# A decoder block on one core: ScalarE writes the residual into the sum banks, and three pieces of the expert phase change their place

## The chip, the cores and the metric

The kernel runs on 1 core of one Trainium2 chip. The metric is the device time of one launch in microseconds. Three runs of the kernel before gave 415.92, 416.0 and 416.49 us, a median of 416.0 us.

## The reference, cut to what matters

256 tokens of width 1024 go through a mixer and through a mixture of experts, all in float32:

```python
alpha = (2.0 * DEPTH) ** 0.25                       # DEPTH = 1
mix = hybrid_mixer(x, w_in, conv_w, w_out_conv, w_out_attn, w_o, slopes)
x = layer_norm(alpha * x + mix, ln1_g, ln1_b)       # x1
ffn = hierarchical_moe(x, w_router_group, w_router_expert, w_gate, w_up, w_down)
x = layer_norm(alpha * x + ffn, ln2_g, ln2_b)
```

The mixer multiplies x by `w_in` (1024 x 5120), makes a gated short convolution and attention with 8 heads out of the columns, sends each through an output matrix, gates the two with sigmoids and multiplies the sum by `w_o`. The router picks, for each token, one of 4 groups and 2 of the 8 experts in it. Each of the 32 experts has `w_gate` and `w_up` (1024 x 256) and `w_down` (256 x 1024): 3 MB an expert, 96 MB in all.

## The kernel before, in words

Each engine has its own program; semaphores tie them together. SyncE (SP) only issues DMAs, in the order in which they are written, and each is held behind the waits ahead of it.

**Mixer.** The weights come in pairs of units (a unit is 1024 x 128 columns, 0.5 MB). For each unit ScalarE makes the high word `wh` (L592), VectorE the low word `wl` (L752), and TensorE multiplies in three passes: high by high, high by low, low by high (`product`, L1073). There are four slots of `wh`/`wl`, so ScalarE may make unit n+4 once TensorE is through with unit n. The first 28 units are unrolled (`for n in range(U0)`, L1137); the rest goes in a loop of three turns over eight units (L1202) and a last part. In a turn, two units give the branches of the convolution and attention (`branches`, L1176), four give gates, and two of `w_o` add into the four sum banks 0 to 3 (`merge`, L1183). Ahead of the last unrolled unit, `seed(False)` (L1147) writes alpha times x into these banks: a matmul of `alpha_i`, the identity times alpha, by each half row of `x1` (L1081). So the banks hold alpha\*x+mix when the last `merge` ends.

**Router.** VectorE scales the router's columns by the norm's gain and offset into `wr` (`scale_router`, L807, at unit 8), 72 columns in 8 chunks. Between the last branches and the last two merges TensorE sums them over the 1024 rows with a matrix of ones, 8 matmuls into bank 4 (L1217 to L1219). Then come the transposes of the sum, the logits (L1237), four matmuls with zeros that clear banks 0 to 3 (L1250), `stay_warm(WARM_ROUTE)` (14 matmuls of the identity by itself whose result nobody reads, L1125), the wait for VectorE's choice of experts (`routed`), five small matmuls for the ranks (L1256 to L1260), and `gather` (L1269), which collects the tokens of four experts, a "quad".

**Experts.** Eight quads, counted here from quad one to quad eight. Each (`quad`, L1290) multiplies by gate and up matrices (L1314), transposes, multiplies by the down matrices in three pieces of the columns (`down`, L1346), scatters into the sum banks (L1355) and gathers the tokens for the next quad. The gate and up matrices have two buffers, the down matrices one, and SP loads into them as they come free (L443 to L482): after quad one's up product the four up matrices of quad three (L456), then, after quad one's down products (`y_ps`, L457), quad two's fourth down matrix and quad three's first three. The last quad waits for each of its matrices by itself, with `stay_warm(WARM_LAST)` behind the waits for its first three up matrices (L1306), 4 matmuls each, and its down matrices come in 12 smaller loads, by pieces (L482). The bank of its up product is waited for expert by expert:

```python
                                for e in range(QE):
                                    pe.wait_ge(last_gu_in[part][e], 16)
                                    if part and e < QE - 1:
                                        stay_warm(WARM_LAST)
```

GpSimd (POOL) makes `x1n`, the first norm's output, meanwhile (L555, L556). Between quad seven and quad eight `seed(True)` (L1377) adds alpha\*x1n into the sum banks, eight matmul instructions. VectorE, ScalarE and GpSimd then do the second norm and SP stores the output.

Of the kernel before, what the change touches and what calls it, by code (L numbers as in the profile page):

```python
# [66 lines left out]
WARM_LAST = 4  # L67
WARM_ROUTE = 14
# [3 lines left out]
def hybrid_block(nc, x, w_in, conv_w, w_out_conv, w_out_attn, w_o, ln1_g, ln1_b,  # L72
# [18 lines left out]
    with ctx:  # L91
# [179 lines left out]
        zl_done = sem("zl_done")  # L271
        sig_done = sem("sig_done")
# [79 lines left out]
        def _(sp):  # L352
# [103 lines left out]
            load_gu(0, 2, parts=[1])  # L456
            sp.wait_ge(y_ps, NY * over)  # L457
            for e in range(NE_EARLY, QE):
                load_dn_one(1, e)
            for e in range(NE_EARLY):  # L460
                load_dn_one(2, e)
# [119 lines left out]
        def _(act):  # L581
# [89 lines left out]
            gates()  # L671
            with act.Fori(0, JP - 1) as j:
                for i in range(UPJ):
                    high(U0 + i + NSPL, j)
                    if i in (1, 2):
                        y_high(j, i - 1)
                    if i == 5:
                        act.wait_ge(unit_done, UPJ * j + U0 + 6)
                        gates()
# [59 lines left out]
        def _(dve):  # L739
# [67 lines left out]
            def scale_router():  # L807
# [8 lines left out]
                ins.then_inc(wrb_done, 1)  # L816
# [241 lines left out]
        def _(pe):  # L1058
# [18 lines left out]
            def seed(over_zeros):  # L1077

                for t in range(TT):
                    for h in range(2):  # L1080
                        mm = pe.matmul(bank[2 * t + h][:, :], alpha_i[:, :],  # L1081
                                       (x1n if over_zeros else x1)[:, t, h * HALF:(h + 1) * HALF],
                                       start=not over_zeros, stop=True, skip_group_check=True)
                        if over_zeros:
                            mm.then_inc(added, 1)
# [51 lines left out]
            for n in range(U0):  # L1137
# [5 lines left out]
                if n == U0 - 1:  # L1143
# [3 lines left out]
                    seed(False)  # L1147
# [54 lines left out]
            with pe.Fori(0, JP - 1) as j:  # L1202
# [3 lines left out]
                for i in range(2, 6):  # L1206
# [3 lines left out]
                            xh, xl).then_inc(unit_done, 1)  # L1210
                for m in range(2):
# [5 lines left out]
            for k in range(KC):  # L1217
                mm = pe.matmul(bank[4][:, 0:2 * NL], ones[:, :], wr[:, k, :],
                               start=(k == 0), stop=(k == KC - 1))  # L1219
            mm.then_inc(bias_ps, 1)  # L1220
# [28 lines left out]
            for b in range(2 * TT):  # L1249
                pe.matmul(bank[b][:, :], zeros_b[:, :],  # L1250
                          zeros_b[:, :].unsqueeze(1).to_broadcast([P, HALF // P, P]),
                          start=True, stop=True, skip_group_check=True)
# [120 lines left out]
            for q in range(NQ):  # L1373
                begin = quad(q, begin, q % 2, q // 2 + 1, q == NQ - 1)
                if q == NQ - 2:
                    pe.wait_ge(x1_done, X1_PARTS)
                    seed(True)  # L1377
# [24 lines left out]
```

## Time and profile before

| | |
|---|---|
| median of three runs | 416.0 us (415.92 to 416.49) |
| the profiled execution | 415.13 us |
| its span, first to last instruction | 413.4 us |
| TensorE busy | 373.6 us (90%) |
| VectorE, ScalarE, GpSimd busy | 166.4, 135.6, 33.3 us |
| mean granted TensorE clock | 0.963 of full speed |
| HBM read | 131.25 MB |

The profiled execution took 1.7 us more than its span, which is what lies around the first and the last instruction, and 0.9 us less than the median. PE is TensorE's matmuls and PEld its weight loads, DVE is VectorE, ACT ScalarE, SPq the DMA queue of SyncE. An fp32 matmul shows as two instructions.

### The profile page before, as it was taken

How to read it: one execution, taken by the hardware profiler on the slowest of the kernel's cores; microseconds unless marked ns; L12 is line 12 of the kernel's file. 1: busy time of each engine (PE TensorE's matmuls, PEld its weight loads, DVE VectorE, ACT ScalarE, POOL GpSimd, SP SyncE). 2: the span in 40 equal slices, each digit the busy share in tenths (PEclk: the TensorE clock that was granted, in tenths of full speed). 3: DMA queues.
4: the chain of work that ended last, by engine and by line, in shares of the span. 5: the costliest groups of instructions: out<-in, count | busy, mean ns of one | idle time of the engine just before them, and what ended most of it. 6: DMA issues, size and time to landing. Idle time of an engine off the chain costs nothing.

```text
span 413.4 us, 8388 instructions
## 1 busy us (share of the span) xinstructions
PE 373.6 (90%) x3461; PEld 302.3 (73%) x3461; DVE 166.4 (40%) x334; ACT 135.6 (33%) x235; POOL 33.3 (8%) x46
## 2 busy tenths in 40 slices
PE   7899899999999999999799999968797398499993
PEld 7899898889899999999767676744565156257653
DVE  2653667777264645554640212191202002012026
ACT  3553455734445444425523131301213013011010
POOL 7000000000000000001000002393000000000004
PEclk9999999999999999999999999998899599599998
DMA  8789884766568676699869999999999999999932
GB/s 275 204 316 371 278 291 153 269 219 205 188 203 298 184 253 186 212 412 426 364 230 423 419 420 422 419 419 418 423 420 420 422 419 421 420 421 419 380 104 101
DMA packets 51956, 132.78 MB, mean 321 GB/s; under 512 B 2978, under 2 KB 37810, under 8 KB 40660
## 3 DMA queue, kind: packets, MB, share of 16 engines
q1 hardware_dynamic: 51620, 132.14, 83.7%
q8 instruction: 25, 0.41, 0.4%
q0 software_dynamic: 304, 0.17, 0.3%
q14 instruction: 7, 0.06, 0.0%
HBM read 131.25 MB, written 1.05 MB: 320 GB/s over the span
## 4 chain that ended last, share of the span: by engine, by line
PE 66%; DMA 13%; DVE 9%; SPq 7%; ACT 3%; issue 2%; POOL 0%; DVEq 0%; ACTq 0%; POOLq 0%
PE bank L1073 25%; DMA gu<-in_w_up 13%; PE bank L1314 11%; PE bank L1192 5%; PE bank L1346 5%; SPq L375 5%; PE bank L1125 4%; PE bank L1269 4%; PE bank L1355 3%; PE bank L1169 3%; DVE wl L752 2%; PE bank L1081 2%; ACT wh L592 1%; SPq L380 1%; PE bank L1237 1%
## 5 line engine op out<-in xcount | busy, mean ns | idle before, releaser
L752 DVE TENSOR_TENSOR wl<-raw,wh 128x1024 fp32r<-128x1024 f32 x54 | 65.9, 1224 | 65.8 <-ACT wh L592 65.5
L1073 PE MATMUL bank<-xh,wh 128*128 128x256 f32 x288 | 82.8, 287 | 1.5 <-DVE wl L798 1.5
L1073 PE MATMUL bank<-xl,wh 128*128 128x256 f32 x288 | 81.5, 283 | 0.0
L1073 PE MATMUL bank<-xh,wl 128*128 128x256 f32 x288 | 81.4, 283 | 0.0
L1314 PE MATMUL bank<-gu,xg 128*32 128x256 f32 x1024 | 63.2, 408 | 19.6 <-DMA gu<-in_w_up 19.6
L592 ACT ACTIVATE wh<-raw 128x1024 fp32r<-128x1024 f32 x54 | 56.7, 1056 | 61.8 <-PE bank L1073 34.4
L1314 PEld LDWEIGHTS bank<-gu,xg 128*32 128x32 f32 x1024 | 34.4, 117 | 46.0 <-issue 27.1
L1073 PEld LDWEIGHTS bank<-xh,wh 128*128 128x128 f32 x288 | 55.2, 192 | 4.1 <-issue 2.0
L1073 PEld LDWEIGHTS bank<-xl,wh 128*128 128x128 f32 x288 | 55.2, 192 | 0.2 <-issue 0.2
L1073 PEld LDWEIGHTS bank<-xh,wl 128*128 128x128 f32 x288 | 55.2, 192 | 0.0
L1269 PE MATMUL bank<-pick,x1p 128*128 128x128 f32 x288 | 33.7, 275 | 1.3 <-DVE pick L957 1.3
L1269 PEld LDWEIGHTS bank<-pick,x1p 128*128 128x128 f32 x288 | 33.5, 192 | 1.7 <-DVE rounds_f L951 1.3
L984 DVE TENSOR_SCALAR xg<-bank,gcol,bcol 128x128 f32<-128x128 f32 x32 | 10.9, 404 | 55.2 <-PE bank L1269 55.2
L1346 PE MATMUL bank<-dn,hT 128*32 128x256 f32 (+1 forms) x348 | 30.1, 461 | 0.0
L1355 PE MATMUL bank<-ys,put 128*128 128x256 f32 (+1 forms) x96 | 30.0, 460 | 0.0
L1125 PE MATMUL bank<-ident 128*128 128x128 f32 x196 | 27.7, 293 | 1.9 <-POOL ident L508 1.9
L1125 PEld LDWEIGHTS bank<-ident 128*128 128x128 f32 x196 | 25.9, 208 | 2.4 <-POOL ident L508 1.8
L1355 PEld LDWEIGHTS bank<-ys,put 128*128 128x128 f32 x96 | 17.5, 190 | 12.1 <-issue 10.5
L705 ACT ACTIVATE xg<-bank,bcol,gcol 128x128 f32<-128x128 f32 x32 | 12.1, 457 | 38.4 <-PE bank L1269 38.4
L1346 PEld LDWEIGHTS bank<-dn,hT 128*32 128x32 f32 x348 | 11.4, 111 | 14.2 <-issue 9.9
L711 ACT ACTIVATE sg<-bank 128x256 f32<-128x256 f32 x8 | 3.1, 384 | 48.9 <-PE bank L1314 48.8
L1015 DVE TENSOR_TENSOR hs<-sg,bank 128x256 f32<-128x256 f32 x8 | 3.4, 419 | 38.2 <-ACT sg L711 38.2
(205 smaller groups left out, 469.6 us busy)
## 6 DMA issues: line engine op xcount, KB each, us to landing
gu<-in_w_up SPq DMA_DIRECT2D x32, 1024.0 KB, 23.4
gu<-in_w_gate SPq DMA_DIRECT2D x28, 1024.0 KB, 18.8
dn<-in_w_down SPq DMA_DIRECT2D x25, 1024.0 KB, 16.2
raw<-in_w_in SPq DMA_DIRECT2D x40, 512.0 KB, 4.7
raw<-in_w_o SPq DMA_DIRECT2D x8, 512.0 KB, 4.6
gu<-in_w_gate SPq DMA_DIRECT2D x8, 512.0 KB, 7.7
raw<-in_w_out_conv SPq DMA_DIRECT2D x4, 512.0 KB, 3.6
raw<-in_w_out_attn SPq DMA_DIRECT2D x4, 512.0 KB, 4.6
```

Of the source, the lines that this page charges most:

```text
L375: sp.dma_start(gu[h][:, e, c, :, :], (wg_v, wu_v)[c][:, bass.ds(q * QE + e, 1), :, :]).then_inc(gu_in[h], 16)
L592: act.activation(wh[:, s, :].rearrange("p (k c) -> p k c", k=KC), raw[:, pair % NRAW, :].rearrange("p (k c) -> p k c", k=KC) [:, :, n % 2 ...
L705: act.activation(xg[:, k, :], bank[4][:, k * P:(k + 1) * P], ACT.Identity, scale=gcol[:, k:k + 1], bias=bcol[:, k:k + 1]).then_inc(xg_a, 1)
L752: dve.tensor_tensor(wl[:, s, :].rearrange("p (k c) -> p k c", k=KC), raw[:, pair % NRAW, :].rearrange("p (k c) -> p k c", k=KC) [:, :, n % ...
L1073: mm = pe.matmul(dst, w[:, k, :], v[:, i, :], start=(i == 0 and w is h and v is high_in), stop=(i == len(ks) - 1 and w is l))
L1125: pe.matmul(bank[b][:, 0:P], ident[:, :], ident[:, :], start=True, stop=True)
L1169: mm = pe.matmul(dst, v[:, k, t * P:(t + 1) * P], w[:, s:s + 2, ws], start=(k == 0 and v is xh and w is wh), stop=(k == KC - 1 and v is xl))
L1192: mm = pe.matmul(bank[2 * t + h][:, :], v[:, m, t * P:(t + 1) * P], w[:, s, h * HALF:(h + 1) * HALF], start=False, stop=True, skip_group_c ...
L1269: mm = pe.matmul(bank[4 + k // 4][:, (k % 4) * P:(k % 4 + 1) * P], x1p[:, t, k, :], pick[:, t, :, :].rearrange("p e s -> p (e s)"), start= ...
L1314: mm = pe.matmul(bank[6 - part][g, 0:DE], xg[:, k, g], w[:, e, part, k, :], start=(k == 0), stop=(k == KC - 1), skip_group_check=True)
L1346: mm = pe.matmul(bank[b][g, 0:hi - lo], hT[:, j, g], dn_of(q, e)[:, j, lo:hi], start=(j == 0), stop=(j == FC - 1))
L1355: pe.matmul(bank[2 * t + lo // HALF][:, lo % HALF:lo % HALF + hi - lo], put[:, t * P:(t + 1) * P], ys[:, lo:hi], start=False, stop=True, s ...
```

## The change

Five edits. (1) `seed(False)` goes: TensorE clears the four sum banks with bf16 zeros at that place, and ScalarE then writes alpha\*x into them, four instructions behind the first sigmoids; TensorE waits for them (`seeded`) before each merge of the loop. (2) VectorE sums the router's columns over the chunks, and TensorE's sum over the rows is one matmul in place of eight. (3) SP issues quad two's fourth down matrix ahead of the last two up matrices of quad three; for this its wait for `y_ps` stands behind two up loads and not four. (4) alpha\*x1n is added behind quad five and not behind quad seven. (5) Matmuls that nobody reads: 2 and not 4 at each of three places in the last quad, 10 and not 14 in the routing.

```diff
-WARM_LAST = 4
-WARM_ROUTE = 14
+WARM_LAST = 2
+WARM_ROUTE = 10
...
             sp.wait_ge(gu_ps, over)
-            load_gu(0, 2, parts=[1])
+            load_gu(0, 2, [0, 1], parts=[1])
             sp.wait_ge(y_ps, NY * over)
             for e in range(NE_EARLY, QE):
                 load_dn_one(1, e)
+            load_gu(0, 2, [2, 3], parts=[1])
             for e in range(NE_EARLY):
                 load_dn_one(2, e)
...
             act.wait_ge(unit_done, U0)
             gates()
+            act.wait_ge(sums_zeroed, 1)
+            for t in range(TT):
+                for h in range(2):
+                    act.activation(bank[2 * t + h][:, :], x1[:, t, h * HALF:(h + 1) * HALF], ACT.Copy,
+                                   scale=ALPHA).then_inc(seeded, 1)
...
-                ins.then_inc(wrb_done, 1)
+                link(ins)
+                dve.tensor_reduce(rsum_b[:, :], wr[:, :, :].rearrange("p k c -> p c k"), AX.X,
+                                  ALU.add).then_inc(wrb_done, 1)
...
-                    seed(False)
+                    zero_sums().then_inc(sums_zeroed, 1)
...
+                pe.wait_ge(seeded, 2 * TT)
                 for m in range(2):
                     merge(j, m, 6)
...
-            for k in range(KC):
-                mm = pe.matmul(bank[4][:, 0:2 * NL], ones[:, :], wr[:, k, :],
-                               start=(k == 0), stop=(k == KC - 1))
-            mm.then_inc(bias_ps, 1)
+            pe.matmul(bank[4][:, 0:2 * NL], ones[:, :], rsum_b[:, :], start=True, stop=True).then_inc(bias_ps, 1)
...
-                if q == NQ - 2:
+                if q == 4:
                     pe.wait_ge(x1_done, X1_PARTS)
-                    seed(True)
+                    add_residual()
```

`zero_sums()` is the four matmuls with zeros that stood at L1249 to L1252 (it is called there too), and `add_residual()` is what `seed(True)` did.

## Rows read from the trace of the kernel before

**Rows 1.** The page's 40 slices of 10.3 us: granted clock and DMA rate

```profile
PEclk9999999999999999999999999998899599599998
...
GB/s 275 204 316 371 278 291 153 269 219 205 188 203 298 184 253 186 212 412 426 364 230 423 419 420 422 419 419 418 423 420 420 422 419 421 420 421 419 380 104 101
```

**Rows 2.** The chain that ended last, in the mixer: start us, us, what

```profile
103.70 3.43 PE bank L1081 x8
107.13 20.15 PE bank L1073 x168
...
183.98 1.74 PE bank L1218 x16
```

**Rows 3.** Timeline (start us, us) behind the last branches, VectorE and TensorE

```profile
185.08 0.99 DVE L862 TENSOR_TENSOR yl<-yt,yh 128x256 fp32r<-128x256 f32 x2
...
185.64 0.47 PE L1192 MATMUL bank<-wh,yh 128*128 128x512 f32 x1
```

**Rows 4.** Timeline of TensorE in the routing (brackets: idle before, releaser)

```profile
196.55 1.03 PE L1250 MATMUL bank<-zeros_b 128*128 128x512 bf16 x4
...
197.42 3.29 PE L1125 MATMUL bank<-ident 128*128 128x128 f32 x28
...
201.57 0.19 PE L1256 MATMUL bank<-chosen,before 128*128 128x32 bf16 x1 [0.86 <-DVE chosen L942]
...
203.12 3.81 PE L1269 MATMUL bank<-pick,x1p 128*128 128x128 f32 x32 [1.25 <-DVE pick L957]
```

**Rows 5.** Timeline of ScalarE, the split behind the first sigmoids

```profile
113.38 1.06 ACT L592 ACTIVATE wh<-raw 128x1024 fp32r<-128x1024 f32 x1
```

**Rows 6.** Groups by line: busy us, mean ns of one, idle before

```profile
L772 DVE TENSOR_REDUCE nmax<-sc 128x1 f32<-128x256 f32 x8 | 3.3, 410 | 0.0
...
L687 ACT ACTIVATE x<-bank 128x512 f32<-128x512 f32 x4 | 2.4, 598 | 4.0 <-PE bank L1192 3.8
```

**Rows 7.** Timeline of VectorE, the first instruction behind the router's columns

```profile
41.73 2.44 DVE L752 TENSOR_TENSOR wl<-raw,wh 128x1024 fp32r<-128x1024 f32 x2 [3.45 <-ACT wh L592]
```

**Rows 8.** Timeline of SyncE's issues: the down matrices behind quad one

```profile
219.78 1.78 SPq L380 DMA_DIRECT2D dn<-in_w_down  x4
```

**Rows 9.** Tile view: the last gate load of quad three, and its time to landing

```profile
L454 SPq DMA_DIRECT2D gu<-in_w_gate x1: 435/435/435, 212.4 to 212.4; - x1
...
DMA to landing us min/median/max: 11.5/11.5/11.5
```

**Rows 10.** Timeline of TensorE: the first product of quads five and six

```profile
296.11 4.23 PE L1314 MATMUL bank<-gu,xg 128*32 128x256 f32 x48 [2.32 <-DMA gu<-in_w_up]
...
327.41 4.07 PE L1314 MATMUL bank<-gu,xg 128*32 128x256 f32 x36 [9.55 <-DMA gu<-in_w_up]
```

**Rows 11.** Timeline of GpSimd: the end of its work on x1n

```profile
275.35 3.82 POOL L556 TENSOR_TENSOR x1n<-x1n,lnb 128x1024 f32<-128x1024 f32 x1
```

**Rows 12.** The chain that ended last: quad five's products, then quad seven's end and quad eight

```profile
296.11 8.80 PE bank L1314 x128
...
379.71 3.44 PE bank L1081 x8
...
386.74 2.88 PE bank L1125 x24
389.61 3.59 PE bank L1314 x64
...
395.37 2.72 PE bank L1346 x32
```

**Rows 13.** Tile view: quad eight's last up load, and its time to landing

```profile
L397 SPq DMA_DIRECT2D gu<-in_w_up x1: 6294/6294/6294, 356.9 to 356.9; - x1
...
DMA to landing us min/median/max: 30.0/30.0/30.0
```

**Rows 14.** Tile view: quad eight's last down load of the second piece, time to landing

```profile
L392 SPq DMA_DIRECT2D dn<-in_w_down x1: 2263/2263/2263, 385.4 to 385.4; - x1
...
DMA to landing us min/median/max: 9.8/9.8/9.8
```

More of the change, by code:

```diff
@@ L271, in hybrid_block @@
         zl_done = sem("zl_done")
+        sums_zeroed = sem("sums_zeroed")
+        seeded = sem("seeded")
         sig_done = sem("sig_done")
@@ L1075, in product, with zero_sums, add_residual @@
                 return mm
-            def seed(over_zeros):
+            def zero_sums():
+                for b in range(2 * TT):
+                    mm = pe.matmul(bank[b][:, :], zeros_b[:, :],
+                                   zeros_b[:, :].unsqueeze(1).to_broadcast([P, HALF // P, P]),
+                                   start=True, stop=True, skip_group_check=True)
+                return mm
+            def add_residual():
                 for t in range(TT):
                     for h in range(2):
[L1081 to L1085, printed above, removed]
+                        pe.matmul(bank[2 * t + h][:, :], alpha_i[:, :], x1n[:, t, h * HALF:(h + 1) * HALF],
+                                  start=False, stop=True, skip_group_check=True).then_inc(added, 1)
             def attention(i):
@@ L1248, in _ @@
             pe.wait_ge(moment_done, TT)
[L1249 to L1252, printed above, removed]
+            zero_sums()
             stay_warm(WARM_ROUTE)
```

## The prediction, made before the kernel was built

> **What bounds the kernel now.** I read the page's slices first [rows 1]. From about 217 us to 382 us the DMA engines move 419 to 423 GB/s without a break, and the granted clock dips in the same stretch, because TensorE waits for weights there. So there are three sections. Up to about 209 us TensorE and, in the routing, VectorE set the pace. From there to quad seven the transfers do: the stream is full, and what matters is only when it starts. From quad seven on, the reader must ask again which comes last, TensorE or a landing.
>
> Next comes the chain that ended last. In the mixer it is TensorE alone, and the seeding of the sum banks stands in it [rows 2]. In the experts it changes between landings and TensorE, and in quad eight it is TensorE from one end to the other: the addition of alpha\*x1n, the matmuls that nobody reads, the up product, the down products [rows 12]. Then I asked for single transfers of quad eight, since a chain that runs over TensorE does not say how soon the next cause would take over [rows 13, 14].
>
> **Seed by ScalarE.** TensorE loses 3.43 us in the chain [rows 2]. It gains four bf16 matmuls with zeros; the same four stand in the routing at 196.55, and the next instruction starts at 197.42 [rows 4], so they cost 0.87 us. Gain on the path: 3.43 - 0.87 = 2.56 us.
>
> ScalarE gains four 128x512 instructions. No row shows one that writes to PSUM. The nearest rows are a copy of that size out of PSUM, 0.60 us, and half of a 128x1024 split, 0.53 us [rows 5, 6]; as upper end I take a whole split, 1.06 us. I take 0.60, the same size and function, so 2.4 us in all (2.1 to 4.2). They are queued ahead of the split of the loop's unit 33 (counted from one), which starts at 113.38 now. Seven units take 20.15 us, so one takes 2.88 us [rows 2]; TensorE begins that unit four units after the unit that starts at 107.13 plus 2.88, at 121.5. The split (1.06) and the low word (some 1.23 on VectorE) would be done at 113.4 + 2.4 + 1.06 + 1.23 = 118.1, all of it 2.56 earlier in the new kernel together with TensorE. There are 3.4 us to spare, and 1.6 us at the upper end. The wait for `seeded` comes two units later still. Behind ScalarE a transfer of `w_out` starts up to 2.4 us later, with more than six us until TensorE needs it. Cost nothing.
>
> **Router columns.** The eight matmuls take 1.74 us [rows 2], one takes some 0.22. But the merge behind them also needs VectorE's `yl`. That instruction starts at 185.08 and the two of them take 0.99, so the first ends at about 185.57, and TensorE starts the merge's matmuls at 185.64 [rows 3]. The wait takes the place of the matmuls: gain 0 to 0.1 us, I take 0. VectorE's sum of 576 elements a partition is, by 0.41 us for 256 [rows 6], about 0.9 us; behind it VectorE sits idle for 3.45 us [rows 7]. Cost nothing, and strided reading at twice that price would change nothing.
>
> **The order of the loads.** Quad two's fourth down matrix lands one or two matrices earlier, quad three's last two up matrices 2.5 us later. TensorE waits some 0.2 us for the first today; in a section that the stream paces this buys nothing. The danger is a hole: two up matrices are now held until SP's wait for `y_ps` at 219.78 [rows 8]. The last gate load, ahead of them all, lands only at 212.4 + 11.5 = 223.9 [rows 9]. So the queue doesn't run dry. Gain and cost nothing.
>
> **Addition behind quad five.** The 3.44 us go from the end of quad seven [rows 12] to a place where TensorE is idle for 9.55 us, ahead of quad six [rows 10]; 6.1 us of it are left. `x1n` is done at 279.2 [rows 11], some 39 us before. Cost nothing there, 3.44 gained behind quad seven.
>
> **Fewer idle matmuls.** In the routing they end 0.86 us before TensorE is let go [rows 4]; VectorE is the path. Four fewer gain nothing and make that idle time longer, which is a rival below. In quad eight 24 instructions become 12: 1.44 us off TensorE [rows 12].
>
> **What takes over in quad eight.** All times here are of the old frame; the stream starts 2.56 us earlier in the new one and so does everything behind it. TensorE alone would gain 3.44 + 1.44 = 4.88 us. It would be through with the gate product and the 12 instructions at 386.74 - 3.44 + 1.44 = 384.7. The last up matrix lands at 356.9 + 30.0 = 386.9 [rows 13]. The up product therefore starts at 386.9 and not at 389.6: gain 2.7. The down products would start at 392.7. The second piece comes 1.75 us behind (two thirds of 2.72, less what is pipelined), at 394.4, but its last matrix lands at 385.4 + 9.8 = 395.2 [rows 14]. In the kernel before it begins near 397.1. So the tail gains about 1.85 us, with 4.88 (no landing is late) and 0 (landings move to where TensorE was) as its ends.
>
> **Sum.** 2.56 + 0 + 0 + 1.85 = 4.4 us. The profiled execution took 415.13 us, so the sum gives 410.7 in its frame; it stood 0.9 us under the median of 416.0, and off the median it is 411.6 us, which I forecast.
>
> **Rivals.**
> *The clock falls in the routing.* TensorE's low-activity time there is 0.86 + 1.25 us, with five tiny matmuls between, and the clock stays at 2.4 GHz [rows 1, 4]. Four matmuls fewer (eight instructions of 3.29 / 28 us) make it 3.05 us. Against it: nothing in this stretch fell so far. For it: at quad five TensorE was idle for only 2.32 us [rows 10], and its products then took 8.80 us [rows 12] where twice the 3.59 of quad eight's half is 7.18, with the clock at half. The price is that difference, 1.6 us, up to 3.8 if all of the gather runs at 1.2 GHz. It gives about 413.3 us. The Trainium skill, "TensorE: Matmul & The Clock Gate", section "HAM oscillation — how this bites in real kernels", speaks against this edit: idle gaps between bursts make the gate throttle again, and each burst then starts cold; by it the shorter filler is a loss, by the rows of the routing alone it is nothing.
> *The stream doesn't move.* If transfers between 175 and 209 us, at 412 and 426 GB/s in two slices [rows 1], set the start of the expert stream, the 2.56 us are lost in a wait: 414.2 us. Against it, the slice at 207 to 217 us shows 230 GB/s: the stream waits for TensorE there.
> *Quad eight follows TensorE.* Landings come earlier than I hold them; 4.88 in place of 1.85: 408.6 us.
> *Quad eight gains nothing,* since the down matrices land last whatever TensorE does: 413.4 us.
> *A hole in the stream, slower.* SP's moved wait keeps two up matrices back from 214 to 219.8 us. If the transfers ahead were done by then, the stream would stand still for up to 5.8 us and all behind it would be that much later: 411.6 + 5.8 = 417.4. It decides from 4.4 us of standstill, that is if the queue were empty by 215.4. Against it stands the landing at 223.9.
>
> **How the numbers follow.** Forecast 0.45; clock in the routing 0.22; quad eight by TensorE 0.09; quad eight nothing 0.11; the stream unmoved 0.06; hole 0.03; the rest 0.04 is for mixtures near no change. A measurement of this kernel tells 0.2%, 0.8 us, from no change. All cases but the hole and part of the rest are faster by more: 0.94, 0.03, 0.03. The range takes in the forecast with both smaller losses, up to 413.9, and half of the way to the case of TensorE alone, down to 409.7.
>
> **What would show it.** Right: L1081 gone from the mixer and four bf16 matmuls of 0.87 us there; no wait of TensorE for ScalarE's copies; a wait of about 1.3 us of TensorE for `yl` before the last merges; the 20 slices of full DMA rate starting 2.6 us earlier; the addition at about 315 us with idle time behind it; in quad eight, waits of TensorE for the last up matrix (2 us) and for the second piece of the down matrices (0.8 us). Wrong: a clock of a half between 199 and 205 us; a slice of DMA rate under 400 between 214 and 225 us; no waits in quad eight; ScalarE's four copies over 1.4 us each.

## The result, and the profile after

The changed kernel took 413.61 us (median of 20 runs) beside 416.49 us of the kernel before (20 runs); the ratio is 0.9938, with a 95% interval of 0.9917 to 0.9958. So it is faster, by some 2.6 us (1.7 to 3.5), where 4.4 us were forecast. Two later sets of 12 runs gave 0.995 (0.9918 to 0.9982) and 0.994 (0.9907 to 0.9973). The ratios leave out slow runs, one of 471.6 us before and two after (418.6 and 2036.5 us). The profiled execution took 414.01 us with a span of 412.0 us, against 413.4 us before. The other executions of one kernel spread over 1.5 to 6 us from set to set, so one trace can show where time goes, and only medians say how much.

**The mixer.** The chain that ended last, of the changed kernel (start us, us, what), answers to [rows 2]:

```profile
104.56 0.88 PE bank L1090 x4
105.44 20.15 PE bank L1083 x168
...
183.47 0.35 DVE yl L872
183.95 5.73 PE bank L1207 x24
```

L1081's 3.43 us are gone and the four matmuls with zeros take 0.88 us; 0.87 was forecast. No wait of TensorE for ScalarE's writes shows. The row with x168 starts at 105.44 us here. Over all traces with the seed by TensorE it starts at 107.57 us on average (6 traces, 106.19 to 108.69), with ScalarE's at 104.59 (14 traces, 103.47 to 105.61): the gain is there, 3.0 us by these means, 2.56 by the forecast. In this pair of traces it is 1.69 us (107.13 and 105.44), of which 1.37 reach quad one.

ScalarE's and VectorE's new instructions, and TensorE at the last merge, in timelines of the changed kernel:

```profile
111.68 2.16 ACT L678 ACTIVATE bank<-x 128x512 f32<-128x512 f32 x4
```

```profile
39.17 1.25 DVE L825 TENSOR_REDUCE rsum_b<-wr 128x72 f32<-128x576 f32 x1
42.59 2.44 DVE L760 TENSOR_TENSOR wl<-raw,wh 128x1024 fp32r<-128x1024 f32 x2 [2.17 <-ACT wh L595]
```

```profile
182.12 0.33 PE L1233 MATMUL bank<-rsum_b,ones 128*128 128x72 f32 x2
183.95 0.47 PE L1207 MATMUL bank<-wh,yh 128*128 128x512 f32 x1 [1.50 <-DVE yl L872]
```

ScalarE's write to PSUM takes 0.54 us each (0.60 taken), VectorE's sum 1.25 us (0.9 taken) with 2.17 us of idle time behind it that were 3.45 [rows 7]. The wait for `yl` is 1.50 us and takes the place of seven matmuls, as forecast.

**The routing.** Timeline of TensorE, answering to [rows 4]:

```profile
195.17 1.90 PE L1090 MATMUL bank<-zeros_b 128*128 128x512 bf16 x4
196.86 2.92 PE L1140 MATMUL bank<-ident 128*128 128x128 f32 x20
200.21 0.19 PE L1266 MATMUL bank<-chosen,before 128*128 128x32 bf16 x1 [0.43 <-DVE chosen L952]
...
201.75 3.81 PE L1279 MATMUL bank<-pick,x1p 128*128 128x128 f32 x32 [1.25 <-DVE pick L967]
```

The gather takes 3.81 us in this trace as before. The zeros take 1.90 us in place of 1.03, at a granted clock of 0.50 where it was 1.00, but TensorE still waits for VectorE behind them (0.43 us where it was 0.86).

**The stream.** Here the forecast goes wrong. SP's issues in a timeline, first of the kernel before, then of the changed one:

```profile
208.85 4.00 SPq L454 DMA_DIRECT2D gu<-in_w_gate  x8
214.03 1.87 SPq L375 DMA_DIRECT2D gu<-in_w_up  x4
```

```profile
207.48 6.31 SPq L456 DMA_DIRECT2D gu<-in_w_gate  x8
213.84 1.19 SPq L377 DMA_DIRECT2D gu<-in_w_up  x2
```

The first request comes 1.37 us earlier, the last of the eight halves of quad three's gate matrices later than before. Busy time by windows of 2 us, from 2 us behind the start of quad one; as its start I take the end of the gather, 206.93 and 205.56 us, 0.07 us behind the start of its first product. The columns are TensorE's matmuls, its weight loads, VectorE, ScalarE and GpSimd, each with its number of instructions; the last columns are the granted clock, the DMA share and GB/s. Before:

```profile
208.93:210.93 2.00, 2.00 (x44) 1.19 (x40) 1.22 (x7) 0.59 (x1) 0.00 (x0) 1.00 0.56 133
210.93:212.93 2.00, 2.00 (x45) 1.18 (x37) 0.82 (x3) 1.08 (x2) 0.00 (x0) 1.00 0.90 328
212.93:214.93 2.00, 2.00 (x29) 1.42 (x22) 0.42 (x1) 0.39 (x1) 0.00 (x0) 1.00 0.93 270
214.93:216.93 2.00, 2.00 (x19) 1.30 (x21) 0.00 (x0) 0.39 (x1) 0.00 (x0) 1.00 1.01 414
```

After:

```profile
207.56:209.56 2.00, 2.00 (x44) 1.20 (x40) 1.22 (x7) 0.59 (x1) 0.00 (x0) 1.00 0.53 150
209.56:211.56 2.00, 2.00 (x45) 1.17 (x37) 0.83 (x3) 1.08 (x2) 0.00 (x0) 1.00 0.86 266
211.56:213.56 2.00, 2.00 (x29) 1.42 (x22) 0.42 (x1) 0.39 (x1) 0.00 (x0) 1.00 0.96 219
213.56:215.56 2.00, 2.00 (x19) 1.31 (x22) 0.00 (x0) 0.39 (x1) 0.00 (x0) 1.00 0.97 363
```

TensorE does the same in both, but fewer bytes come: 266, 219 and 363 GB/s in place of 328, 270 and 414. From there on both move 420 GB/s. The sign of error that the forecast had named, a rate under 400 GB/s between 214 and 225 us, is there: 363 up to 215.56 us. The tile view of the last up load of quad eight in the changed kernel, answering to [rows 13]:

```profile
L399 SPq DMA_DIRECT2D gu<-in_w_up x1: 6298/6298/6298, 356.0 to 356.0; - x1
...
DMA to landing us min/median/max: 31.1/31.1/31.1
```

It lands at 387.1 us; before it was 386.9, with quad one started 1.37 us later. I call the time from the start of quad one's products to this landing the **lag**: 386.9 - 206.93 = 180.0 us before, 387.1 - 205.56 = 181.5 us after (each good to 0.1 us). It is 1.5 us longer, which eats up the 1.37 us of these two traces. Two parts of it can be read from the rates. In the first 16 us of quad one 303 GB/s came before and 277 after, that is 0.42 MB less, and at 420 GB/s this is 1.0 us. And up to the landing some 73.6 MB came before and 73.9 MB after (409 and 407 GB/s over 180.0 and 181.6 us): more of the later transfers had gone ahead of it. Why they do isn't shown.

**Quad eight.** Timeline of TensorE of the changed kernel, answering to [rows 12]:

```profile
384.64 0.71 PE L1140 MATMUL bank<-ident 128*128 128x128 f32 x4 [0.88 <-DMA gu<-in_w_up]
387.15 3.66 PE L1324 MATMUL bank<-gu,xg 128*32 128x256 f32 x64 [1.80 <-DMA gu<-in_w_up]
...
395.63 1.07 PE L1356 MATMUL bank<-dn,hT 128*32 128x256 f32 x16 [0.79 <-DMA dn<-in_w_down]
```

The two waits are the forecast ones: 1.80 us for the last up matrix (2 forecast) and 0.79 us for the second piece (0.8 forecast). From that up landing to the end of the span it takes 24.9 us, where it took 26.5: 1.6 us off this part. The addition has moved to where it hides; what follows it still waits for a transfer:

```profile
318.19 3.60 PE L1099 MATMUL bank<-x1n,alpha_i 128*128 128x512 f32 x8
326.45 4.07 PE L1324 MATMUL bank<-gu,xg 128*32 128x256 f32 x36 [4.66 <-DMA gu<-in_w_up]
```

### The profile page after: what moved, and what is told of

It reads as the page before. It is cut to its first block, busy times and chain, and to the rows that moved or that the text cites. A ratio compares the mean times of both kernels' runs of the same rounds, so it can differ in the third digit from the quotient of the medians.

```text
span 412.0 us, 8317 instructions
## 1 busy us (share of the span) xinstructions
PE 370.3 (90%) x3423; PEld 298.4 (72%) x3423; DVE 166.6 (40%) x335; ACT 137.5 (33%) x239; POOL 33.4 (8%) x46
## 4 chain that ended last, share of the span: by engine, by line
PE 53%; DMA 21%; DVE 10%; SPq 10%; ACT 3%; issue 2%; POOL 0%; DVEq 0%; ACTq 0%; POOLq 0%
PE bank L1083 23%; DMA gu<-in_w_up 13%; PE bank L1324 8%; DMA dn<-in_w_down 7%; PE bank L1207 5%; SPq L377 5%; PE bank L1356 5%; SPq L394 3%; PE bank L1184 3%; PE bank L1140 2%; DVE wl L760 2%; PE bank L1279 2%; PE bank L1365 2%; DMA raw<-in_w_in 1%; ACT wh L595 1%
## 5 line engine op out<-in xcount | busy, mean ns | idle before, releaser
L1140 PE MATMUL bank<-ident 128*128 128x128 f32 x176 | 26.3, 299 | 2.7 <-POOL ident L511 1.9
L1140 PEld LDWEIGHTS bank<-ident 128*128 128x128 f32 x176 | 24.3, 213 | 3.7 <-POOL ident L511 1.9
L1356 PEld LDWEIGHTS bank<-dn,hT 128*32 128x32 f32 x348 | 11.6, 112 | 17.0 <-issue 10.6
L1033 DVE COPY ys<-bank 128x256 f32<-128x256 f32 x8 | 3.4, 425 | 39.1 <-PE bank L1356 39.1
L728 ACT ACTIVATE ys<-bank 128x512 f32<-128x512 f32 (+1 forms) x16 | 7.8, 491 | 32.8 <-PE bank L1356 32.8
```

Source lines behind the costliest of these rows:

```text
L1140: pe.matmul(bank[b][:, 0:P], ident[:, :], ident[:, :], start=True, stop=True)
L1356: mm = pe.matmul(bank[b][g, 0:hi - lo], hT[:, j, g], dn_of(q, e)[:, j, lo:hi], start=(j == 0), stop=(j == FC - 1))
```

## The experiments

Theory A is the forecast's: the terms add, and a start earlier by x makes the end earlier by x. Theory B: part of an earlier start is given back in the first 14 us of the stream. Theory C came last: a packet of an instruction queue falls on the first requests for halves.

### One part alone, and both kernels again

```diff
 # seed_only: the kernel before, with the seed by ScalarE alone
 # tail_only: the kernel before, with the addition behind quad five and
-WARM_LAST = 4
+WARM_LAST = 2
```

> The changed kernel again, as the anchor of this batch. Theory A (the two terms of the forecast add up, 2.56 us from the mixer and 1.85 us from quad eight): 4.4 us faster than the kernel before, a ratio of 0.989. Theory B (the mixer's gain is lost for the most part between quad one and the start of the full transfer stream, quad eight's is whole): 2 to 3 us faster, ratio about 0.994. In this one trace both show waits of TensorE in quad eight, about 1.8 us for the last up matrix and 0.8 us for the second piece of the down matrices; B shows the last up matrix landing no more than 1 us earlier than at 386.9 us, A 2 to 3 us earlier.

> The kernel before again, for a second trace of it: how far the start of quad one, the landing of quad seven's last up matrix (357.0 us in the first trace) and that of quad eight's (386.9) move from run to run without any change. Theory A needs them to repeat within 0.5 us; if they move by over 1 us between two executions of one kernel, single traces can't carry the difference between A and B.

> The kernel before with edit 1 alone (zeros by TensorE, ScalarE writes alpha*x). Theory A: 2.56 us faster, ratio 0.994, and every landing from quad three on 2.5 us earlier. Theory B: the merges end 2.5 us earlier, but the landings of quads five to eight at most 1 us earlier; the time 0.5 to 1 us faster, ratio 0.998. Quad eight is bound by TensorE in both, with no wait for a landing over 0.5 us.

> The kernel before with edit 4 and the part of edit 5 in quad eight alone: alpha*x1n behind quad five, 2 and not 4 idle matmuls at three places. Both theories: 1.85 us faster, ratio 0.9955, with TensorE waiting about 2 us for the last up matrix and about 0.8 us for the second piece of the down matrices; were quad eight paced by TensorE alone it would be 4.9 us, ratio 0.988.

Measured: after_again 414.45 us (ratio 0.995, 0.9918 to 0.9982); before_again 416.0 (0.9999, 0.9973 to 1.0026); seed_only 413.61 (0.9938, 0.9912 to 0.9963); tail_only 414.41 (0.997, 0.9942 to 0.9997). By the medians each part alone is worth 1.2 to 2.6 us and the two together 2.1 to 2.6, where their sum would be 3.8. The intervals are too wide to show a difference from that sum, let alone which part shrinks: seed_only alone gives the whole 2.56 us that were forecast for it. What speaks for Theory B is the traces. The lag is 180.0 us in before_again and 179.9 in tail_only, and 182.3 in after_again and 183.2 in seed_only. But one trace doesn't stand for a median: in seed_only's the last up matrix lands at 387.4 us, no earlier than before, and the span is 413.0 us, 0.4 less than before, while its median is 2.4 us lower than that of before_again. Quad eight hides some of a longer lag there, since the kernel before has 2.7 us to spare at this landing (it lands at 386.9 and the product starts at 389.6), and the changed kernel has none. The rest of this gap stays open.

### A later start, whole matrices, and two edits undone

```diff
 # start_late: the changed kernel
             gather(0)
+            stay_warm(22)
```

```diff
 # gate_whole: the changed kernel
-            for i in range(2):
-                ks = slice(i * KHALF, (i + 1) * KHALF)
-                sp.wait_ge(gate_ps[i], over)
-                for e in range(QE):
-                    sp.dma_start(gu0[:, e, 0, ks, :], wg_v[:, 2 * QE + e, ks, :]).then_inc(gate2_in, 16)
+            sp.wait_ge(gate_ps[1], over)
+            for e in range(QE):
+                sp.dma_start(gu0[:, e, 0, :, :], wg_v[:, 2 * QE + e, :, :]).then_inc(gate2_in, 16)
...
-                            pe.wait_ge(gate2_in, 16 * QE * 2)
+                            pe.wait_ge(gate2_in, 16 * QE)
```

```diff
 # order_old: the changed kernel
-            load_gu(0, 2, [0, 1], parts=[1])
+            load_gu(0, 2, parts=[1])
...
-            load_gu(0, 2, [2, 3], parts=[1])
```

```diff
 # warmroute14: the changed kernel
-WARM_ROUTE = 10
+WARM_ROUTE = 14
```

> The changed kernel with 22 idle matmuls (some 2.6 us at the price of the idle ones in the rows) between the gather of the routing and quad one. Nothing ahead of quad one moves; quad one, and with it the first request for quad three's gate matrices, comes 2.6 us later. It takes the earlier start away and leaves every other part of the change in. Theory A (each microsecond of the start is a microsecond of the end): 2.6 us slower than the changed kernel, about 416.2 us, that is 0.999 of the kernel before. Theory B (an earlier start is mostly given back, since the first 14 us of the stream then move less): at most 1 us slower, the 12 us behind the start move 3.8 MB or more in place of 3.4 to 3.6, and the last up matrix lands within 0.8 us of 387.1.

> The changed kernel, with quad three's four gate matrices requested whole, in four transfers of 1 MB once both halves of the gate product are through, instead of in eight halves of 512 KB, the first four of them 1.8 us earlier. In the traces so far the stream moves 200 to 290 GB/s in the 8 us in which the halves travel and 420 GB/s with whole matrices. Theory A (the stream loses by its start, and the start is what counts): the request comes 1.8 us later, the end about 1.8 us later, 415.4 us. Theory B in one form (the halves themselves are the slow part of the ramp, through their packets of half the size): the 12 us from the start of quad one plus 2 move 3.6 MB or more in spite of the later request, the last up matrix lands up to 1.5 us earlier, and the kernel is as fast or up to 1.5 us faster. Theory B in its other form (the ramp is slow whatever is asked for, since TensorE, ScalarE and the queue start together): the rate in the window falls to some 250 GB/s and the kernel is 1 to 2 us slower.

> The changed kernel with the old order of the loads (all four up matrices of quad three ahead of the fourth down matrix of quad two). Theory A: no difference over 0.3 us, since the section is paced by the stream and the queue never runs dry; TensorE waits 1.5 to 2.5 us for the fourth down matrix of quad two, as in the two kernels with one part alone, and makes it good by quad seven. A rival (the new order causes part of the lost microseconds): 0.5 to 1.5 us faster than the changed kernel, with a last up matrix that lands as much earlier. Other rival (the moved load is worth something): up to 1 us slower.

> The changed kernel with 14 idle matmuls in the routing instead of 10. Theory A: no difference over 0.3 us; the gather takes 3.8 us in some executions and 5.4 in others with either count, as one trace of each kernel showed. The rival (the shorter filler lets the clock fall in more executions): up to 1.6 us faster in the median, with a gather of 3.8 us and a granted clock near 1 from 200 to 205 us.

start_late: 417.31 us (1.0026, 1.0 to 1.0052). I had mis-sized the edit: 22 idle matmuls are 44 instructions and took 5.08 us, not 2.6. By the ratios of the same set (0.9943 and 0.993 for its two near copies, below) it is 3.7 us slower than they are, for a start 5.1 us later. Its lag is 180.2 us, as in the kernel before, while its two near copies have 181.9 and 182.3. So the extra matmuls put the lag right, and 1.4 us of 5.1 come back (1.9 by the lags). The 1.4 is as large as the intervals allow for chance; the lags are the firmer part.

gate_whole: 412.91 us (6 runs; 0.9921, 0.9891 to 0.9951), lag 180.3 us, though it asks for the first gate byte 1.7 us later. The median can't be told from that of the changed kernel. Its windows (from 4 us behind the start of quad one) show why the lag is shorter:

```profile
207.96:209.96 2.00, 2.00 (x45) 1.18 (x36) 0.82 (x3) 1.09 (x2) 0.00 (x0) 1.00 0.73 139
209.96:211.96 2.00, 2.00 (x29) 1.42 (x22) 0.42 (x1) 0.38 (x1) 0.00 (x0) 1.00 1.02 430
211.96:213.96 2.00, 2.00 (x19) 1.31 (x22) 0.00 (x0) 0.39 (x1) 0.00 (x0) 1.00 1.01 426
```

The stream is full 2.4 us behind the request (207.61 us); with halves it takes 6 us before the change and 8 or more after it. The Trainium skill, "DMA: Bandwidth & Descriptors", section "Measured (HBM→SBUF, 128 partitions, SWDGE, issued from GpSimd)", advises transfers of 1 MiB or more for three quarters of the peak rate; these traces agree in kind, with 430 GB/s for the 1 MB loads where the halves of 512 KB ran at 219 to 328, on SP's queue and not on GpSimd's. They agree for the start of the stream alone: 8 to 10 us behind the start of quad one the kernel before moves 414 GB/s, and of its eight halves only four have landed by 10.6 us.

order_old: 413.85 us (0.9943, 0.9915 to 0.9971), warmroute14: 413.87 us (0.993, 0.9904 to 0.9956). Both undone edits are worth nothing that can be measured, as forecast.

### Is it the start or the halves, and the clock in quad eight

```diff
 # before_gate_whole: the kernel before, with gate_whole's edit
 # whole_late: gate_whole, with start_late's edit
 # after_warm8: the changed kernel; whole_warm8: gate_whole; both with
-WARM_LAST = 2
+WARM_LAST = 2, 2, 8
...
-                                        stay_warm(WARM_LAST)
+                                        stay_warm(WARM_LAST[e])
```

> The kernel before, with quad three's gate matrices requested in four whole transfers, 1.8 us later than the first halves. In the kernels with the seed by TensorE the first request for a half is not held up (12 us of the stream move 3.8 to 3.95 MB, SP issues the eight halves in 4.0 to 5.6 us), so there is little for the whole matrices to give back. Theory B (the earlier start alone meets slow halves): no change, within 0.5 us of the kernel before. Theory A (whole matrices are better whatever the start): about as much faster as they made the changed kernel, 1 us.

> The changed kernel with whole gate matrices and 22 idle matmuls ahead of quad one. Those turned out as 44 instructions and 5.08 us in start_late, not 2.6: there a start 5.1 us later cost 3.4 us of the median, so a third of an earlier start is given back with halves. Theory B (the slow halves give it back): with whole matrices nothing is given back, 4.6 to 5.1 us slower than the kernel with whole gates alone, about 417.7 us, and from the start of quad one to the last up matrix both take the same 180.4 us. Rival (any earlier start is given back, whatever is requested): 3.4 us slower again, 416.3 us.

> The changed kernel with 2, 2 and 8 idle matmuls in place of 2, 2 and 2 between the up matrices of quad eight. In three of seven traces with two of them the up product behind took 5.35 us in place of 3.66, after a wait of 1.8 us for the last matrix: the granted clock was lower there. Theory B (the clock in quad eight takes back part of the quad-eight term in some executions; 8 matmuls end at 386.5 and the matrix lands at 387.1): no up product of 5.35 us, 0.3 to 0.8 us faster in the median. Theory A (the clock is chance and costs nothing, since a landing comes behind it anyway): no difference over 0.3 us.

> The changed kernel with whole gate matrices and 2, 2 and 8 idle matmuls in quad eight. If the two causes are what keeps the change from its 4.4 us, this one comes to 411.6 to 412.2 us, 4 us or more under the kernel before, and is the fastest of all. If they are not, it stays at 412.9 or above.

before_gate_whole: 416.51 us (1.0015, 0.9986 to 1.0043), lag 180.3: no gain. whole_late: 417.71 us (1.0038, 1.0008 to 1.0067), lag 180.6; by the ratios 5.0 us slower than whole_warm8 (0.9917) for a start 5.1 us later. With whole matrices the start counts in full, and nothing is given back. That speaks for Theory B, and it puts the loss in the halves. By the medians it is weak, 5.0 us with an uncertainty of 1.7 against 3.7 with 1.4; the lags are clearer, 180.3 to 180.6 us with whole matrices wherever the start lies.

after_warm8: 413.65 us (0.9928, 0.9902 to 0.9954), not to be told from the changed kernel. whole_warm8: 412.45 us (0.9917, 0.9889 to 0.9945), not to be told from gate_whole, and 0.25 us above the range expected of it. What they were for is this. The up product of quad eight in gate_whole, and in whole_warm8 (timelines):

```profile
384.41 5.35 PE L1322 MATMUL bank<-gu,xg 128*32 128x256 f32 x64 [1.83 <-DMA gu<-in_w_up]
```

```profile
383.87 3.66 PE L1322 MATMUL bank<-gu,xg 128*32 128x256 f32 x64 [0.32 <-DMA gu<-in_w_up]
```

Behind 1.8 us of idle time it takes 5.35 us in 3 of the 11 traces with two idle matmuls ahead (a granted clock of 0.68 there in gate_whole), and 3.66 in the other eight. With eight ahead it is 3.66 us in all three traces. In gate_whole 25.6 us pass from the up landing to the end, in the changed kernel 24.9: the second piece no longer waits, so 0.7 of the 1.7 us arrive at the end. The Trainium skill, "TensorE: Matmul & The Clock Gate", section "HAM oscillation — how this bites in real kernels", warns of this pattern, a wait for a transfer and then a burst at half clock, for longer waits than this one; it happens here behind 1.8 us of idle time, in some executions only, at a mean price of about 0.2 us, too small for these medians.

### What holds the halves up

The queue view of windows of 0.3 us shows one packet of an instruction queue close to the first requests. The kernel before (window 208.1 to 208.4; the busy slice is the 18th to 19th of 40, so it starts at 208.24 us) and the changed one (207.5 to 207.8, starting at 207.71 us):

```profile
GB/s 0 0 0 0 0 0 0 0 0 0 0 0 0 0 0 0 0 0 2185 0 0 0 0 0 0 0 0 0 0 0 0 0 0 0 0 0 0 0 0 0
...
q8 instruction: 1, 0.02, 20.1%
```

```profile
GB/s 0 0 0 0 0 0 0 0 0 0 0 0 0 0 0 0 0 0 0 0 0 0 0 0 0 0 0 0 2185 0 0 0 0 0 0 0 0 0 0 0
...
q8 instruction: 1, 0.02, 20.0%
```

20% of 16 engines for 0.3 us is 0.96 us of one engine, and 25 packets of q8 with 0.41 MB in all, as the page counts them, are 16 KB each. The packet runs from 1.3 to 2.3 us behind the start of quad one before, and from 2.2 to 3.1 us after the change. SP asks for the first half at 1.9 us and for the second at 2.3. The tile view of that second issue (issue ns min/median/max), before and after:

```profile
L454 SPq DMA_DIRECT2D gu<-in_w_gate x1: 433/433/433, 209.2 to 209.2; - x1
```

```profile
L456 SPq DMA_DIRECT2D gu<-in_w_gate x1: 1185/1185/1185, 207.9 to 207.9; - x1
```

It takes 0.43 us where the packet is through, and 1.19 us where it is under way; it ends at 3.5 us, 0.37 us behind the packet. This repeats: in all ten traces in which the second issue takes longer than 0.43 us (0.61 to 1.56), it ends 0.37 us behind the end of the packet, to 0.01 us. In the other five with halves, and in the five with whole matrices, the packet had ended at least that much before the issue would end by itself. So the packet is what holds this issue up.

```diff
 # halves_together: the changed kernel
-                sp.wait_ge(gate_ps[i], over)
+                sp.wait_ge(gate_ps[1], over)
```

```diff
 # before_route and after_route: 16 in place of 14 and 10, and ahead of the gather
+            stay_warm(5)
             pe.wait_ge(rank_read, 1)
 # whole_warm8_route: the same in whole_warm8; after_third: the changed kernel again
```

```diff
 # before_few: the kernel before
-            stay_warm(WARM_ROUTE)
+            for _ in range(15):
+                pe.matmul(bank[7][:, :], zeros_b[:, :],
+                          zeros_b[:, :].unsqueeze(1).to_broadcast([P, HALF // P, P]), start=True, stop=True)
```

> The changed kernel once more, unchanged, beside the three others of this call. Theory B (part of the gain is given back in the stream's first 14 us, and by the clock in some executions): 413.6 to 414.5 us, 0.993 to 0.996 of the kernel before; start of quad one to last up matrix 181.6 us or more. Theory A (the terms add up): 411.6 us.

> The changed kernel with quad three's gate matrices still in eight halves of 512 KB, but all of them requested behind the second half of the gate product, 3.7 us after the start instead of 2.0 and 3.7. If the early request is what goes wrong (whatever competes 2 to 4 us behind an early start), SP issues the eight without stalls, in 4 us, the rate rises to over 400 GB/s within 4 us of the request, and the start-to-last-up-matrix time is that of the whole matrices, 180.4 us: 412.9 us. If the halves as such are slow, the stalls come again 1.8 us later and the time from start to last up matrix is 183 us or more: 415 to 416 us.

> The kernel before with 16 idle matmuls in place of 14 in the routing, and 5 more behind the five small ones, ahead of the gather: they fill idle stretches of 0.86 and 1.25 us. If the clock falls there because TensorE idles, no gather takes 5.44 us any more and the median is 0.5 to 0.8 us lower (a third to a half of the executions save 1.6 us). If the fall has another cause (gathers of 5.44 us come in the kernel before with only 0.86 us of idle time ahead, as in its second trace), there is no difference.

> The fastest version so far (changed kernel, whole gate matrices, 2, 2 and 8 idle matmuls in quad eight) with the same filling of the routing. If the clock in the routing costs part of the gain: 411.7 us and a gather of 3.8 us, the fastest of all, some 4.4 us under the kernel before. If not, 412.4 us as without it.

> The changed kernel, gate matrices in halves as it has them, with 16 idle matmuls in place of 10 and 5 more ahead of the gather: 11 more of them, 44 TensorE instructions, in stretches in which TensorE is idle. Theory C (the earlier start isn't given back because it is early: a packet of the instruction queue falls on the first requests for halves when fewer TensorE instructions stand ahead of quad one): the packet is found 1.1 us behind the start of quad one instead of 2.2, SP issues the eight halves in about 4 us instead of 6, the 12 us of the stream move 3.9 MB, start to last up matrix is 180.0 us instead of 181.2 to 182.5, and the median is 412 to 412.8 us. Theory B (the early start meets slow halves): no difference to the changed kernel but for the clock, 413.2 to 414 us, issue in 6 us.

> The kernel before, with its 14 idle matmuls of the routing (fp32 128x128, 56 TensorE instructions, 3.29 us) replaced by 15 with zeros (bf16 128x512, 30 instructions, about as long). Nothing else changes, the start of quad one stays where it is. Theory C: the packet moves from 1.3 to about 2 us behind the start, the issue of the halves takes 5.5 to 6.3 us in place of 4.0 to 4.3, start to last up matrix grows from 180.0 to 181.5 us or more, and the kernel is 1.2 to 2.5 us slower than before, 417.2 to 418.5 us. Theory B: no difference, 416 us, 180.0 us.

All traces with eight halves, sorted by the end of the packet (halves_together stands last, since its first request comes at 3.7 us and not at 1.9). Packet, SP's issue and lag are in us, the packet counted from the start of quad one:

| kernel | packet | SP's issue of the 8 | lag | median us |
|---|---|---|---|---|
| before_route | 0.6 to 1.7 | 4.09 | 179.9 | 415.87 |
| before_again | 1.1 to 2.2 | 4.31 | 180.0 | 416.0 |
| before | 1.3 to 2.3 | 4.00 | 180.0 | 416.49 |
| start_late | 1.1 to 2.3 | 4.00 | 180.2 | 417.31 |
| tail_only | 1.1 to 2.5 | 5.57 | 179.9 | 414.41 |
| after_route | 1.7 to 2.6 | 5.72 | 182.1 | 412.0 |
| warmroute14 | 1.7 to 2.7 | 6.12 | 182.3 | 413.87 |
| seed_only | 1.3 to 2.7 | 6.35 | 183.2 | 413.61 |
| before_few | 1.6 to 2.9 | 6.12 | 182.6 | 417.58 |
| changed kernel | 2.2 to 3.1 | 6.31 | 181.5 | 413.61 |
| order_old | 2.1 to 3.1 | 5.52 | 181.9 | 413.85 |
| after_warm8 | 2.0 to 3.2 | 6.08 | 182.5 | 413.65 |
| after_third | 2.2 to 3.4 | 5.99 | 181.2 | 413.17 |
| after_again | 2.2 to 3.5 | 6.20 | 182.3 | 414.45 |
| halves_together | 2.1 to 3.0 | 3.93 | 181.7 | 413.87 |

In two ways the table is less tidy than Theory C. tail_only has the held-up issue, the least of the ten (0.61 us), and 5.57 us for the eight, and its lag is 179.9. And the lag doesn't follow the length of the stall: it is 181.2 us in after_third, whose second issue took 1.44 us, and 182.1 in after_route with 0.71.

before_few (1.002, 0.9988 to 1.0051) carries the most. It has nothing of the change; only fewer TensorE instructions stand ahead of quad one. The packet moves from 1.1 and 1.3 us to 1.6, the issue of the halves grows from 4.0 to 6.12 us, the lag from 180.0 to 182.6, and its windows look like those of the changed kernel:

```profile
213.25:215.25 2.00, 2.00 (x44) 1.18 (x37) 0.82 (x3) 1.08 (x2) 0.00 (x0) 1.00 0.80 246
215.25:217.25 2.00, 2.00 (x29) 1.42 (x22) 0.42 (x1) 0.39 (x1) 0.00 (x0) 1.00 0.99 238
217.25:219.25 2.00, 2.00 (x19) 1.30 (x21) 0.00 (x0) 0.39 (x1) 0.00 (x0) 1.00 0.94 330
```

Quad one starts at 209.25 us, later than in all the others of the table but start_late (210.88), so an early start is not needed for the loss. The median is 1.3 us above the kernel before (0.8 by the ratio), at or below the low end of what was expected, and its interval reaches no change; the trace is the firmer part. It has a blemish: the substitutes took 4.74 us, not 3.3, and TensorE's wait of 0.86 us for VectorE's choice is gone behind them, so they start quad one later by themselves. It still waited 1.25 us ahead of the gather. The slower median therefore says nothing of the stream; the lag, counted from quad one, does.

after_route (412.0 us, 6 runs; 0.9876, 0.9842 to 0.991) has the best median of all, within the 412 to 412.8 expected, but not for the reason given: the packet moved to 1.7 us and not to 1.1, the halves are still issued in 5.72 us, and the lag stays at 182.1. So this run does not support Theory C as it was meant to, and what made it fast is open; with 6 runs it may be chance, as whole_warm8_route (413.22 us, 0.9936, 0.991 to 0.9962), with the same filling, gained nothing.

halves_together (413.87 us; 0.9942, 0.9911 to 0.9974): once the packet is through, SP issues the eight in 3.93 us without a stall, as the first reading expected. The lag doesn't reach 180.4. Its windows:

```profile
210.29:212.29 2.00, 2.00 (x44) 1.17 (x37) 0.82 (x3) 1.08 (x2) 0.00 (x0) 1.00 0.63 162
212.29:214.29 2.00, 2.00 (x29) 1.42 (x22) 0.42 (x1) 0.38 (x1) 0.00 (x0) 1.00 0.92 354
214.29:216.29 2.00, 2.00 (x19) 1.30 (x21) 0.00 (x0) 0.38 (x1) 0.00 (x0) 1.00 0.94 262
```

354 and then 262 GB/s: this is the dip that the kernel before has too (328, 270), and that whole matrices don't have. So, by one trace of halves_together against five with whole matrices, halves cost about 1.4 us of ramp at the same request (181.7 against 180.3), the early request gives this back (180.0), and where the packet stretches the second issue to 0.7 us or more it is lost again. Neither reading was right by itself.

before_route: 415.87 us (1.0006, 0.9981 to 1.0031), no difference. after_third: 413.17 us, as the changed kernel is.

## Why the prediction was right or wrong

**Seed by ScalarE.** Right in every step up to quad one: 3.43 us go, 0.88 come, TensorE never waits for ScalarE's writes.

**Router columns, order of the loads, fewer idle matmuls in the routing.** Right, no gain and no cost. Undone, the order and the 14 gave 413.85 and 413.87 us; the columns were not undone by themselves and are read from the timeline alone.

**Addition and idle matmuls in quad eight.** Right, 1.85 us forecast. From the last up landing to the end it took 26.5 and 26.8 us in two traces of the kernel before, and 24.9, 24.6 and 24.5 in three of the changed one: 1.6 to 2.3 us. By itself (tail_only) it gave 1.2 us in the median, with an interval of 0.1 to 2.4. In 3 of 11 traces the clock takes 0.7 of it back, which no step of mine had; I had looked for the clock in the routing only.

**The step that failed** is "the stream starts 2.56 us earlier in the new one and so does everything behind it". The first request does come earlier, but the way from quad one to the last landing is not a constant: 180.0 us before, 181.2 to 182.3 us in three traces of the changed kernel. That is 1.2 to 2.3 us off the 2.56. With the mean of the three (181.7) the sum is 2.56 - 1.7 + 1.85 = 2.7 us; the three ratios (0.9938, 0.995, 0.994) give 2.6, 2.1 and 2.5. What lengthens the lag is shown in part: the held-up issue behind the packet is, and that whole matrices bring the changed kernel back to 180.3 us; how the one leads to the other isn't. The medians can't divide the shortfall between the parts, so this rests on the traces. That 413.61 us stands under the upper end of the stated range, 413.9, is luck: that end was set for losses in the routing's clock and in quad eight, and this one wasn't among them. (Half of the way to TensorE alone, the stated reason for the lower end, would be 410.1 us and not 409.7.)

The rival "the stream doesn't move" had the right place and the wrong cause: I tied it to transfers ahead of quad one, and those are through by then in every trace. The forecast looked at SP's waits, and not at how long the issue behind them takes.

**The clock in the routing.** The rival's price was right, its condition not. For its price the forecast took quad five's products as run with the clock at half; over their 8.80 us the granted clock is 0.81, so a part of them was. And the section of the Trainium skill that the prediction cites speaks of longer gaps than those in the routing, so the loss that the prediction reads from it doesn't follow from it. The gather takes 5.2 to 5.44 us in 2 of 6 traces with 14 idle matmuls ahead, in 6 of 10 with 10, and in none of 3 with both idle stretches filled. So it falls before the change as well, and whether it does so more often after it, which would be 0.4 us in the mean, stays open.

**Open.** That q8 brings TensorE's instructions is inferred from how the packet moves with their number (4 idle matmuls more: 2.2 to 1.7 us; 11 more: 2.2 to 1.1 in whole_warm8_route, and only to 1.7 in after_route), no view says it. That a second issue longer by 0.3 to 1.1 us goes with a lag longer by 1.2 to 3.2 us is seen in nine traces, the way from the one to the other isn't; in tail_only an issue longer by 0.2 us left the lag as it was. And why seed_only's median gains the whole 2.4 us while its trace shows a gain of 0.4 isn't known.

## What to carry to other kernels

When a stream of transfers follows compute, a gain ahead of it has to be followed through the stream's own start: compare the time from the trigger to a late landing, and the issue time of the first transfers, and not only the trigger. Large first transfers made that start robust here: whole 1 MB matrices asked for 1.7 us later had a lag of 180.3 to 180.6 us in five traces, halves one of 179.9 to 183.2. No median shows that gain by itself. And after an edit that makes TensorE wait for landings, look for a slower product right behind the wait.

## What the runs showed of the hardware

- A 16 KB packet of an instruction queue takes 1.0 to 1.5 us on one DMA engine; an issue on SP's queue that met it took 0.6 to 1.6 us in place of 0.43, and ended 0.37 us behind it in all ten cases. In the nine traces with an early request for halves in which the packet ended 2.6 us or more behind the start of quad one, the second and third window of the stream moved 178 to 285 GB/s, in the other five 264 to 338.
- With fewer TensorE instructions ahead, that packet comes later in the part behind, which the edit doesn't touch: with 15 bf16 matmuls in place of 14 fp32 ones (30 instructions in place of 56) it began at 1.6 us in place of 1.1 and 1.3, and the way to the last landing was 2.6 us longer in the one trace.
- ScalarE writes 128x512 fp32 from SBUF to PSUM in 0.54 us, and copies as much out of PSUM in 0.60 us [rows 6].
